# The last twelve tokens of a spatial gating unit, mixed for four groups in one product

## What was changed

The tail's `v` goes to a tile of its own (`vtail`) and is normalised into `vq`, which holds four groups at partitions 0, 32, 64 and 96, for two halves. `wq` holds the twelve-token weights of four groups as a block diagonal. One product for each half and each 128 features mixes the tail of all groups, in front of the sixth mix. Gain and bias of the tails are then done for all tiles at once, and their gates in two parts: rows 0 to 11, and rows 12 to 15. The output projection's row 0 waits for the first part, row 12 for the second.

```diff
+TAIL_MIX, TAIL_FIRST = 5, 6
+TAIL_ROWS = (slice(0, 2 * TAIL_FIRST), slice(2 * TAIL_FIRST, KS))
...
                     pe.wait_ge(biased, g)
+                if g == TAIL_MIX:
+                    pe.wait_ge(tail_norm, 4)
+                    pe.wait_ge(wq_full, 4)
+                    for f in range(2):
+                        for h in range(2):
+                            pe.matmul(ps[:, 6 + f, TAIL + 48 * h:TAIL + 48 * h + 48], vq[:, h, 128 * f:128 * f + 128],
+                                      wq[:, h, :, :].rearrange("p q n -> p (q n)"), start=True, stop=True, skip_group_check=True)
                 for f in range(2):
-                    for t in range(3):
-                        out = ps[:, 6 + f, 128 * t:128 * t + (128 if t < 2 else NL)]
-                        wc = slice(0, WIN) if t < 2 else slice(WIN, WIN + NL)
...
+                    for t in range(2):
...
-            run("out", gh, gl, slice(0, N), ready=rows_in(g_lo, 0), after={0: mixes(GROUPS - 1)})
+            def gated_rows(k):
+                pe.wait_ge(g_lo, k + 1)
+                if k == 0:
+                    pe.wait_ge(tail_lo, 1)
+                if k == 2 * TAIL_FIRST:
+                    pe.wait_ge(tail_lo, 2)
+
+            run("out", gh, gl, slice(0, N), ready=gated_rows, after={0: mixes(GROUPS - 1)})
...
+            def gate_tail_hi(part):
+                rows = TAIL_ROWS[part]
+                act.wait_ge(tail_gated, part + 1)
+                act.activation(gh[:, rows, TAIL:N], u[:, rows, TAIL:N], ACT.Copy).then_inc(tail_hi, 1)
...
                 u_pair(g)
+            gate_tail_hi(0)
             gate_hi(GROUPS - 2)
...
-                for t in range(3):
+                for t in range(2):
                     row = v[:, t, GW * g:GW * g + GW]
...
+            def tail_normal(q):
+                rows = slice(32 * q, 32 * q + NL)
+                src = vtail.rearrange("p (h q f) -> p q h f", h=2, q=4)[:, q]
+                dve.tensor_scalar(vq[rows, :, :], src, mv[0:NL, 2, 0:1], rln[0:NL, 2:3], sub, mult).then_inc(tail_norm, 1)
+
+            def tails():
+                src = ps[:, 6:8, TAIL:TAIL + 96].rearrange("p f (g n) -> p f g n", g=GROUPS)
+                dst = tb.rearrange("p (g f) n -> p f g n", f=2)
+                cols_ = ln_cols[:, 0, :].rearrange("p (g f) -> p f g", f=2)
+                for f in range(2):
+                    dve.tensor_tensor(dst[:, f], src[:, f], cols_[:, f].unsqueeze(2).to_broadcast([128, GROUPS, NL]),
+                                      mult).then_inc(tail_gain, 1)
+                dve.wait_ge(tail_gain, 2)
+                dve.tensor_tensor(tb[:, :, :], tb[:, :, :], row_bias[:, :, WIN:WIN + NL], add).then_inc(tail_bias, 1)
+
+            def tail_gate(part):
+                rows = TAIL_ROWS[part]
+                dve.wait_ge(tail_bias, 1)
+                dve.wait_ge(u_gelu, (TAIL_FIRST, GROUPS)[part])
+                dve.tensor_tensor(u[:, rows, TAIL:N], u[:, rows, TAIL:N], tb[:, rows, :], mult).then_inc(tail_gated, 1)
+
+            def tail_gate_lo(part):
+                rows = TAIL_ROWS[part]
+                dve.wait_ge(tail_hi, part + 1)
+                dve.tensor_tensor(gl[:, rows, TAIL:N], u[:, rows, TAIL:N], gh[:, rows, TAIL:N].bitcast(f32),
+                                  sub).then_inc(tail_lo, 1)
...
+                if g == TAIL_MIX:
+                    tails()
                 for f in range(2):
                     c, bias = ln_cols[:, 0, 2 * g + f:2 * g + f + 1], row_bias[:, 2 * g + f, :]
...
-                    ins = dve.scalar_tensor_tensor(mb[:, f, TAIL:N], ps[:, 6 + f, TAIL:N], c, bias[:, WIN:WIN + NL], mult, add)
...
                 split_lo(dve, VCH + g + SPLIT)
                 if g >= 1:
                     gate(g - 1)
+                if g < 4:
+                    tail_normal(g)
+                if g == GROUPS - 1:
+                    tail_gate(0)
+            tail_gate_lo(0)
             gate_lo(GROUPS - 2)
...
             def last_gates(g):
+                tail_gate(1)
                 mix_bias(g)
                 gate(g)
+                tail_gate_lo(1)
                 gate_lo(g)
```

More of the change, by code:

```diff
@@ L218, in step_program @@
         with ExitStack() as s:
-            v = sb("v", [128, 3, SGU], stack=s)
-            lngb = sb("lngb", [NL, 2, 2, GW], stack=s)
+            v = sb("v", [128, 2, SGU], stack=s)
+            ln_tail = sb("ln_tail", [128, 2, 2, GW], stack=s)
+            vq = sb("vq", [128, 2, GW], stack=s)
+            wq = sb("wq", [128, 2, 4, NL], stack=s)
+            tb = sb("tb", [128, KS, NL], stack=s)
             ln_cols = sb("ln_cols", [128, 2, KS], stack=s)
@@ L223, in step_program @@
             row_bias = sb("row_bias", [128, KS, WIN + NL], stack=s)
-            mb = sb("mb", [128, 2, N], stack=s)
+            mb = sb("mb", [128, 2, TAIL], stack=s)
             xt = sb("xt", [128, KD, NL], stack=s)
@@ L234, in step_program @@
                 bs = sb("bs", [128, GROUPS, N], stack=s2)
+                vtail = sb("vtail", [NL, SGU], stack=s2)
             with ExitStack() as s2:
@@ L287, in step_program @@
             sem(n) for n in ("x_ld", "gain_ld", "ws_ld", "bs_ld", "table_ld", "conv_ld", "attn_ld"))
-        ln_ld = [sem("ln_ld0"), sem("ln_ld1")]
+        ln_ld, wq_full, tail_norm, tail_gain, tail_bias, tail_gated, tail_hi, tail_lo = (
+            sem(n) for n in ("ln_ld", "wq_full", "tail_norm", "tail_gain", "tail_bias", "tail_gated", "tail_hi", "tail_lo"))
         x_ld2 = sem("x_ld2")
@@ L528, in load, with ln_load @@
                 sp.dma_start(chunk_buffer(q), stream[q]).then_inc(w_in[slot_of(q)], 16)
[L530 to L533, removed]
+            def ln_load(q):
+                for k in range(2):
+                    rows = ln_in[k].rearrange("(h q f) -> q h f", h=2, q=4)[q]
+                    sp.dma_start(ln_tail[32 * q:32 * q + NL, k, :, :], rows.partition_broadcast(NL)).then_inc(ln_ld, 16)
             sp.dma_start(x[:, 0:4, :], x_in[:, 0:4, :]).then_inc(x_ld, 16)
@@ L548, in _ @@
             load(5)
-            ln_load(0)
-            ln_load(1)
             for q in range(6, CHUNKS):
                 load(q)
-                g = q - (VCH - 1) - RAW - 1
-                if 2 <= g < GROUPS:
-                    ln_load(g)
+                if VCH + 1 <= q < VCH + 5:
+                    ln_load(q - VCH - 1)
                 if q == VCH + 4:
@@ L568, in _ @@
                 if q == CHUNK0["out"] + 6:
-                    sp.wait_ge(v_bias, GROUPS)
-                    sp.dma_start(v_rows, v[SM - TB[2]:SM - TB[2] + NT, 2, :]).then_inc(rows_out, 16)
+                    sp.wait_ge(v_bias, 4)
+                    for i in range(4):
+                        at = 32 * i + SM - TB[2]
+                        sp.dma_start(v_rows.rearrange("t (h q f) -> q t h f", h=2, q=4)[i], vq[at:at + NT, :, :]).then_inc(rows_out, 16)
                 if q == C_Q + RAW:
@@ L583, in _ @@
                 sp.dma_start(y_out[:, m, :], x[:, m, Q0:N]).then_inc(y_done, 16)
-            sp.wait_ge(rows_out, 16)
+            sp.wait_ge(rows_out, 64)
             sp.wait_ge(kv_out, 64)
@@ L696, in mix @@
                     pe.wait_ge(biased, g)
-                for f in range(2):
-                    for t in range(3):
-                        out = ps[:, 6 + f, 128 * t:128 * t + (128 if t < 2 else NL)]
-                        wc = slice(0, WIN) if t < 2 else slice(WIN, WIN + NL)
-                        ins = pe.matmul(out, v[:, t, GW * g + 128 * f:GW * g + 128 * f + 128], wsr[:, g, wc], start=True,
-                                        stop=True, skip_group_check=True)
+                if g == TAIL_MIX:
[5 more added lines that the diff above has]
+                                      wq[:, h, :, :].rearrange("p q n -> p (q n)"), start=True, stop=True, skip_group_check=True)
+                for f in range(2):
+                    for t in range(2):
+                        ins = pe.matmul(ps[:, 6 + f, 128 * t:128 * t + 128], v[:, t, GW * g + 128 * f:GW * g + 128 * f + 128],
+                                        wsr[:, g, 0:WIN], start=True, stop=True, skip_group_check=True)
                 ins.then_inc(mixed, 1)
@@ L974, in v_take @@
                     act.wait_ge(products, TILE_END["v", b, t])
-                    src, rows = ps[:, (3 * b + t) % 6, :], slice(0, 128)
+                    c = slice(512 * b, 512 * b + 512)
                     if t == 2:
@@ L978, in v_take @@
                         act.wait_ge(consts, 2)
-                        src, rows = ends[:, 0, :], slice(0, NL)
-                    act.activation(v[rows, t, 512 * b:512 * b + 512], src, ACT.Gelu_apprx_tanh,
-                                   scale=rtok[rows, t:t + 1]).then_inc(v_gelu, 1)
+                        act.activation(vtail[:, c], ends[:, 0, :], ACT.Gelu_apprx_tanh, scale=rtok[0:NL, 2:3]).then_inc(v_gelu, 1)
+                    else:
+                        act.activation(v[:, t, c], ps[:, (3 * b + t) % 6, :], ACT.Gelu_apprx_tanh,
```

(58 more changed lines are left out.)

## What the kernel has to compute

```python
def sgu_mixer(h, w_in, ln_g, ln_b, w_s, b_s, w_out):
    z = gelu(h @ w_in)
    u, v = split(z, 2, axis=-1)
    v = layer_norm(v, ln_g, ln_b)
    # chunks of 128 tokens, 8 groups of 256 features, w: causal half of w_s
    mixed = einsum('gts,bnsgc->bntgc', w, v_in_chunks_and_groups) + b_s.T[:, :, None]
    return (u * mixed) @ w_out, v
```

## Where the time went without the edit

| | |
|---|---|
| time, median of 3 | 576.9 us (576.75 to 576.96) |
| the profiled execution's own time | 577.05 us |
| its span on the slowest core | 575.2 us (all cores 573.0 to 575.2) |
| mean granted TensorE clock | 0.994 on that core |
| busy: TensorE / VectorE / ScalarE / GpSimd | 97% / 72% / 51% / 29% |
| TensorE's share of the chain that ended last | 94% |

### Its profile

The page is one execution under the profiler, slowest core; times in us unless marked ns, Lnnn a source line. Parts: engine busy times, 40 slices in busy tenths (PEclk is TensorE's granted clock), DMA queues, the critical chain, the costliest instruction groups (busy, mean ns, idle before and its releaser), DMA issues.

```text
span 575.2 us, 10665 instructions; the slowest of 8 cores (573.0 to 575.2 us)
## 1 busy us (share of the span) xinstructions
PE 558.4 (97%) x4303; PEld 531.5 (92%) x4303; DVE 414.6 (72%) x724; ACT 291.4 (51%) x438; POOL 164.5 (29%) x204
## 2 busy tenths in 40 slices
PE   1999999999999999999999999999899999999998
PEld 1776799999999999999999999999788999999998
DVE  3586689986675899898999555535755799999210
ACT  4675583443445666565655454421646766664000
POOL 2604902223142133434342022221313433233000
PEclk9999999999999999999999999999989999999999
DMA  8964379442744445454453535425407898888980
GB/s 235 325 228 148 146 224 327 153 169 91 264 148 175 166 174 210 156 180 187 158 210 147 219 149 211 154 74 179 153 10 224 278 273 264 271 254 263 276 269 19
DMA packets 18801, 111.58 MB, mean 194 GB/s; under 512 B 2744, under 2 KB 4888, under 8 KB 5816
## 3 DMA queue, kind: packets, MB, share of 16 engines
q1 hardware_dynamic: 18752, 110.90, 57.5%
HBM read 109.52 MB, written 1.61 MB: 193 GB/s over the span
## 4 chain that ended last, share of the span: by engine, by line
PE 94%; DVE 2%; DMA 1%; ACT 1%; issue 1%; POOL 0%; SPq 0%; DVEq 0%; ACTq 0%
PE ps L680 20%; PE ps L674 18%; PE ps L675 18%; PE ps L671 16%; PE ps L677 8%; PE ps L620 7%; PE ps L701 2%; DMA raw<-stream 1%; PE ps L624 1%; PE ps L808 1%; PE ps L857 1%; DVE pr L1366 0%; PE ps L841 0%; ACT v L980 0%; ACT wh L363 0%
## 5 line engine op out<-in xcount | busy, mean ns | idle before, releaser
L371 DVE TENSOR_TENSOR wl<-raw,wh 128x2048 fp32r<-128x2048 f32 (+1 forms) x80 | 176.3, 2205 | 56.9 <-ACT wh L363 56.9
L680 PE MATMUL ps<-xs,wl 128*128 128x268 f32 (+1 forms) x776 | 206.5, 266 | 0.0
L363 ACT ACTIVATE wh<-raw 128x2048 fp32r<-128x2048 f32 (+1 forms) x80 | 143.6, 1795 | 102.6 <-PE ps L680 89.1
L674 PE MATMUL ps<-xs,wh 128*128 128x268 f32 x512 | 147.7, 288 | 0.0
L680 PEld LDWEIGHTS ps<-xs,wl 128*128 128x128 f32 x776 | 146.8, 189 | 0.0
L675 PE MATMUL ps<-xs,wh 128*128 128x268 f32 x512 | 146.5, 286 | 0.0
L675 PEld LDWEIGHTS ps<-xs,wh 128*128 128x128 f32 x512 | 96.4, 188 | 0.1
L674 PEld LDWEIGHTS ps<-xs,wh 128*128 128x128 f32 x512 | 96.4, 188 | 0.1
L677 PE MATMUL ps<-xs,wh 128*128 128x280 f32 x264 | 66.8, 342 | 0.0
L1511 POOL COPY a_ring<-past 128x4 f32<-128x4 f32 x44 | 45.6, 1042 | 73.5 <-DVE fs L1291 73.2
L1273 DVE SCALAR_TENSOR_TENSOR cb<-a_ring,conv,cb 128x270 f32<-128x270 f32 (+1 forms) x176 | 65.1, 433 | 0.0
(11 more groups left out here) (177 smaller groups left out, 930.8 us busy)
## 6 DMA issues: line engine op xcount, KB each, us to landing
raw<-stream SPq DMA_DIRECT2D x100, 1024.0 KB, 6.0
x<-x_in SPq DMA_DIRECT2D x2, 536.0 KB, 7.7
bs<-bs_in SPq DMA_DIRECT2D x1, 1072.0 KB, 23.9
wsr<-ws_in SPq DMA_DIRECT2D x1, 560.0 KB, 16.2
y_out<-x SPq DMA_DIRECT2D x8, 70.0 KB, 5.1
table<-table_in SPq DMA_DIRECT2D x1, 516.0 KB, 10.4
rot<-rot_in SPq DMA_DIRECT2D x1, 268.0 KB, 13.5
k_out<-kT SPq DMA_DIRECT2D x1, 268.0 KB, 7.9
```

Source lines behind the costliest of these rows:

```text
L363: act.activation(wh[:, i % SPLIT, c], chunk_buffer(q)[:, c], ACT.Copy).then_inc(w_hi, 1)
L371: dve.tensor_tensor(wl[:, i % SPLIT, c], chunk_buffer(q)[:, c], wh[:, i % SPLIT, c].bitcast(f32), sub).then_inc(w_lo, 1)
L674: pe.matmul(o, high, hi[:, k, c], start=k == 0, stop=False, skip_group_check=True)
L680: ins = pe.matmul(o, low, hi[:, k, c], start=False, stop=k == K - 1, skip_group_check=True)
```

## Expected

The prediction took TensorE to bound the stretch from the hidden tiles into the output projection. Its sum: 576.9 - 2.3 (shorter mixes) + 5.2 (wait) + 0.9 (clock drop) = 580.7 us, range 578.7 to 582.8.

## Measured

Run time went up by 1.8%.

With the change the kernel takes 587.1 us where the kernel before takes 576.9 us: a ratio of 1.0176, interval 1.0165 to 1.0187, so slower by 10.1 us. The profiled execution took 586.98 us, its slowest core spanned 585.2 us; the eight cores span 580.4 to 585.2 us.

A forecast was written before the change was run, and what follows sets the result against it.

The forecast's parts named there:

- TensorE bounds the stretch: From the hidden tiles through each mix into the output projection, TensorE's products run without a gap, so any wait is lost.
- The wait itself: Before the output projection's first row: TensorE waits until twelve rows' tails are multiplied, rounded and subtracted, forecast at about 5.2 us.
- Its length: TensorE's stand before the projection: 4.4 us to the end of group 6's gate, then multiply, copy, subtract; about 5.2 us.
- The clock: After TensorE's hole at the projection its clock may drop near 1.2 GHz; 0.9 us added, half of one such stretch's cost.
- The gain: In the mixes: four fewer passes each, 3.3 us over eight, less 0.8 us for eight new passes; taken as 2.3 us.
- The discount for narrow passes: In the mixes: narrow passes may run a little faster than wide ones, so the saving was taken as only 2.3 us.
- The way to the other side: VectorE and ScalarE, relieved of small tail operations, finish tails before the projection asks: 574.6 us; chance of faster 0.09.

## Looking back

### Why the prediction was right in its direction and wrong in its size

The main cause of the slowdown: the output projection's first row waits until VectorE has gated the tails of the first twelve rows, which stands last in VectorE's loop, and TensorE stood for 9.9 us there, then ran at half clock for 4.6 us. About half of the 9.9 us comes from GpSimd's work, which the change moved beside VectorE's operations there. With those tails gated one group earlier and all else of the change kept, the kernel took 573.8 us against 576.6 us before: the change without its wait is a gain.

- TensorE bounds the stretch, so what it waits for is lost. Right. The kernel before with nothing but a wait of 4.5 us put in front of the projection took 583.5 us, 6.9 us more than without.
- The wait itself: tails behind the split of a weight chunk and the gate of group 6, then multiply, copy and subtract. Right, link by link: the chain of waits of the changed kernel runs through just these.
- Its length, forecast as 5.2 us. This step failed: 9.9 us. The sum took VectorE's durations from the kernel before, where the gate took 0.70 us. But the change also moves GpSimd's work on the output rows of `v`: eight pairs of narrow operations, one pair behind each mix, become eight operations of 512 columns in a row, and they start behind the sixth mix and end at 135.6 us, beside the chain up to the tails' subtract. The prediction put that at nothing, without a reason. There the gate took 1.75 us, the multiply of 144 columns 1.36 us, the split 3.27 us. With GpSimd held back until the tails were done they took 0.68, 0.30 and 2.29 us, TensorE waited 5.1 us, and the kernel took 581.8 us. So the forecast of 5.2 us fits a kernel in which GpSimd is out of the way, in part by luck: from the mix to the end of the gate it took 4.0 us there and not the 4.4 us of the sum, and from there to the first product 1.1 us and not 0.8. 4.8 us of the wait are GpSimd's.
- The clock, put in with 0.9 us as a drop that may come. It came: granted 0.51 for 4.6 us after the hole, 21 products at 0.225 us instead of 0.1225, 2.1 us. This term was undersized: it was half of what one low stretch in the attention costs (in the kernel before, 4 us at 0.56 and 0.59, about 1.7 us lost), the half standing for a doubt. The wait of 4.5 us put into the kernel before dropped the clock as well.
- The gain, forecast as 2.3 us. It is 2.8 us by the run with the tails gated early. The distance from mix to mix fell from 7.29 to 6.83 us, about 0.45 us for four narrow passes, and the eight new passes cost about 0.8 us: 8 x 0.45 - 0.8 = 2.8 us. The discount for narrow passes was not due.
- The way to the other side, 574.6 us if the tails were done in time. They were not in the change; with them gated one group earlier the kernel took 573.8 us, so the size was near.

The sum with measured terms is 576.9 - 2.8 + 9.9 + 2.1 = 586.1 us. On the slowest core of the changed kernel's profile the time from the first mix to the attention's first key product grew from 302.3 to 311.6 us, 9.3 us beside this sum's 9.2 us. The last 1 us lies behind that, in the attention; there the granted clock of that core was 0.66 and 0.83 in two stretches of 10 us after the change, and 0.83 and 0.83 before. On cores 0 to 3 of the same execution it read 1.00 there, and they span 580.4 to 581.4 us. So the cores differ, the slowest one sets the time, and whether the change moves the clock there is not shown.

### What to carry to other kernels

When work for several tiles is gathered into one step, look at who asks for it first: here row 0 of the next product asked for a step that stood last in another engine's loop, and moving that step up one turn made 587 us into 574. When durations for a new wait are taken from the trace before, look also at what the change puts on the other engines in that stretch; a side job moved in time can double them. A hole in TensorE can cost more than its length: here 4.5 us cost 6.9.

### What the runs showed of the hardware

Several of VectorE's operations with both inputs in SBUF were longer beside GpSimd, those that read PSUM were not. Beside GpSimd and without it: a 128x512 multiply 1.75 and 0.68 us, a 128x192 sum 1.10 and 0.36 us, a 128x144 multiply 1.36 and 0.30 us; the bias, which reads PSUM, took 0.86 and 0.88 us for two, and the take of a pair of `u` from PSUM 0.70 and 0.72 us. GpSimd was slowed too: its eight operations took 15.6 us beside VectorE's chain and 11.1 us behind it. Not every meeting cost VectorE time: with the tails gated early a split and a gate beside GpSimd took 2.28 and 0.68 us, as long as alone, and the GpSimd operations there took 3.43 and 1.83 us where one alone takes 1.26. The Trainium skill, page "SBUF — State Buffer", section "Who interferes with whom", says that a VectorE instruction with two SBUF inputs contends with a GpSimd instruction that reads SBUF. The same page of the Trainium skill, section "SBUF: two separate sides", says that the one of the two that starts first keeps the shared port pair for the whole instruction while the other waits. The changed kernel's trace agrees: a GpSimd operation began at 130.69 us and ended at 133.89 us, and the gate that began at 132.69 us ended about 0.5 us after it, though alone it takes 0.68 us. In the two meetings that cost VectorE nothing the starts lie at most 0.02 us apart, too close to tell which was first.

The half clock after a hole did not grow with the hole. On the slowest cores it lasted 4.6 us after 9.9 us, about 5.4 us after 5.1 us (GpSimd held back) and about 5.9 us after 4.5 us (the wait put into the kernel before); over all eight cores 3.4 to 6.1, 4.5 to 6.1 and 4.0 to 5.9 us. The clock fell while TensorE stood, earlier on some cores than on others, and with the wait of 4.5 us the core on which it fell last had the most left behind the hole: granted 0.89 over the wait and then 5.9 us at half clock, where two cores had 0.68 and then 4.0 us.
